# Latent attention: turned rope rows as extra columns of the query weight, the shared rope key turned once, query and key heads alternating

### What does this kernel compute?

```python
def rms_norm_2(t, gain):
    y = t * lax.rsqrt(jnp.mean(t * t, axis=-1, keepdims=True) + NORM_EPS)
    return y * gain

def apply_rope_tail(t, cos, sin):
    head, tail = t[..., :-MLA_ROPE], t[..., -MLA_ROPE:]
    tr = tail.reshape(tail.shape[:-1] + (2, 2, ROPE_AXIS_PAIRS))
    x1, x2 = tr[..., 0, :], tr[..., 1, :]
    c, s = cos[:, None], sin[:, None]
    rot = jnp.stack([x1 * c - x2 * s, x2 * c + x1 * s], axis=-2).reshape(tail.shape)
    return jnp.concatenate([head, rot], axis=-1)

def mla_queries(c_q, cq_gain, w_uq, q_gain, rope):
    q = (rms_norm_2(c_q, cq_gain) @ w_uq).reshape(b, n, MLA_HEADS, MLA_QK)
    q = rms_norm_2(q, q_gain)
    return apply_rope_tail(q, rope[0], rope[1])    # context: no rope

def mla_keys_values(c_kv, k_rope, ckv_gain, w_ukv, k_gain, rope):
    kv = (rms_norm_2(c_kv, ckv_gain) @ w_ukv).reshape(b, n, MLA_HEADS, MLA_NOPE + MLA_V)
    k_nope, v = kv[..., :MLA_NOPE], kv[..., MLA_NOPE:]
    k_r = jnp.broadcast_to(k_rope[:, :, None, :], (b, n, MLA_HEADS, MLA_ROPE))
    k = rms_norm_2(jnp.concatenate([k_nope, k_r], axis=-1), k_gain)
    return apply_rope_tail(k, rope[0], rope[1]), v
```

### What does the change do?

The query weight gets 32 more columns per head, so that the raw product also yields the partner of every rope row (rows 96 to 127). One VectorE operation then multiplies the tile by the gain and by a table that holds ones, cosines and signed sines. The key side turns the shared rope key once per layer: a product places it and its partners in 64 rows, VectorE multiplies by gain and table, and a second product adds the halves and writes the sum to both places. The scores of x tokens contract over all 128 rows, and the sum over them finishes the turn of the query. The product with the fixed matrix for each head and three VectorE operations for each head go away; the last multiplication by the inverse root stays. Heads are walked in the order query 0, key 0, query 1, key 1 and so on, and the key's square of the rope rows is made once per layer.

```diff
+HEADS = [h + kind * MLA_H for h in range(MLA_H) for kind in range(2)]
...
-        plan.block(L + "uq", t["w_uq"][l], 2, MLA_H * MLA_QK)
-        plan.block(L + "ukv", t["w_ukv"][l], 1, MLA_H * (MLA_QK + MLA_V))
+        plan.block(L + "uq", t["w_uq"][l], 2, MLA_H * P)
+        plan.block(L + "ukv", t["w_ukv"][l], 1, MLA_H * (P + MLA_V))
-        raw(0)
-        for i in range(n):
-            if i + 1 < n:
-                raw(i + 1)
+        raw(HEADS[0])
+        for at_head, i in enumerate(HEADS):
+            if at_head + 1 < n:
+                raw(HEADS[at_head + 1])
-            plan.tile(f"{L}rx{i}", "dve")
...
+        TURN, KR_AT, FOLD = ROPE[:, 0:2 * S], ROPE[0:MLA_ROPE, 2 * S:2 * S + P], ROPE[:, 2 * S + P:2 * S + 2 * P]
...
-        KRB, KRG = PS[0:MLA_QK, 4, :], A[0:MLA_QK, 10240:10752]
+        KRB, KRF, KRG, KRM = PS[:, 4, :], PS[:, 5, :], A[:, 10240:10752], A[:, 10752:11264]
...
-            return dense_units(lambda h, c: b["MQ"][0:MLA_QK, h, c:c + P],
-                               lambda h, c, n: b["MK"][0:MLA_QK, h, c:c + n],
+            return dense_units(lambda h, c: b["MQ"][0:P if c < S else MLA_QK, h, c:c + P],
+                               lambda h, c, n: b["MK"][0:P if c < S else MLA_QK, h, c:c + n],
...
                     if i < MLA_H:
                         for k in range(2):
-                            mm = pe.matmul(bank[0:MLA_QK, 0:T], Wq[:, k, hd * MLA_QK:hd * MLA_QK + MLA_QK],
-                                           b["CQ"][:, k, 0:T], start=(k == 0), stop=(k == 1))
+                            mm = pe.matmul(bank[:, 0:T], Wq[:, k, hd * P:hd * P + P], b["CQ"][:, k, 0:T],
+                                           start=(k == 0), stop=(k == 1))
                     else:
-                        mm = pe.matmul(bank[0:MLA_QK, :], Wk[:, 0, hd * MLA_QK:hd * MLA_QK + MLA_QK],
-                                       b["CKV"][:, 0, :], start=True, stop=True)
+                        mm = pe.matmul(bank, Wk[:, 0, hd * P:hd * P + P], b["CKV"][:, 0, :], start=True, stop=True)
                     mm.then_inc(tile_ready, 1)
                 pe.matmul(KRB, KR_AT, b["KR"], start=True, stop=True).then_inc(rope_key, 1)
-                raw(0)
-                for i in range(2 * MLA_H):
-                    if i + 1 < 2 * MLA_H:
-                        raw(i + 1)
+                raw(HEADS[0])
+                for n, i in enumerate(HEADS):
+                    if n + 1 < 2 * MLA_H:
+                        raw(HEADS[n + 1])
+                    if n == 0:
+                        pe.wait_ge(rope_key_scaled, 2 * l + 1)
+                        pe.matmul(KRF, FOLD, KRM, start=True, stop=True).then_inc(rope_key, 1)
                     Ti = T if i < MLA_H else 512
                     bank = open_tile(f"{L}ss{i}")
-                    pe.wait_ge(ml_sq, c["ml"] + i + 1)
-                    pe.matmul(bank[0:MLA_QK, 0:Ti], ONES[0:MLA_QK, 0:MLA_QK], SQ[0:MLA_QK, i % 2, 0:Ti], start=True,
-                              stop=True).then_inc(tile_ready, 1)
-                    bank = open_tile(f"{L}rx{i}")
-                    pe.wait_ge(freed["dve"], plan.freed[f"{L}raw{i}"][1])
-                    src = b["MQ"][0:MLA_QK, i, 0:S] if i < MLA_H else b["MK"][0:MLA_QK, i - MLA_H, 0:S]
-                    pe.matmul(bank[0:MLA_QK, 0:S], ROT, src, start=True, stop=True).then_inc(tile_ready, 1)
+                    pe.wait_ge(ml_sq, c["ml"] + n + 1)
+                    pe.matmul(bank[:, 0:Ti], ONES[0:MLA_QK, :], SQ[0:MLA_QK, n % 2, 0:Ti], start=True, stop=True
+                              ).then_inc(tile_ready, 1)
                 c["ml"] += 2 * MLA_H
                 for j in range(4):
                     bank = open_tile(f"{L}mv{j}")
                     pe.matmul(bank, b["CKV"][:, 0, j * P:j * P + P],
-                              Wk[:, 0, MLA_H * MLA_QK:MLA_H * MLA_QK + 512], start=True, stop=True
+                              Wk[:, 0, MLA_H * P:MLA_H * P + 512], start=True, stop=True
...
-                def square(i):
+                def square(n):
+                    i = HEADS[n]
                     Ti = T if i < MLA_H else 512
                     M = MLA_QK if i < MLA_H else MLA_NOPE
-                    if MLA_H <= i < MLA_H + 2:
-                        act.wait_ge(rope_key, l + 1)
-                        act.wait_ge(tile_ready, plan.tile_at[f"{L}ss{i - 2}"] + 1)
-                        act.activation(SQ[MLA_NOPE:MLA_QK, i % 2, :], KRB[MLA_NOPE:MLA_QK, :], ACT.Square)
-                    act.activation(SQ[0:M, i % 2, 0:Ti], bank(f"{L}raw{i}")[0:M, 0:Ti], ACT.Square).then_inc(ml_sq, 1)
+                    if n == 1:
+                        act.wait_ge(rope_key_scaled, 2 * l + 1)
+                        act.activation(SQ[MLA_NOPE:MLA_QK, 1, :], KRB[MLA_NOPE:MLA_QK, :], ACT.Square)
+                    act.activation(SQ[0:M, n % 2, 0:Ti], bank(f"{L}raw{i}")[0:M, 0:Ti], ACT.Square).then_inc(ml_sq, 1)
                 square(0)
-                for i in range(2 * MLA_H):
-                    if i + 1 < 2 * MLA_H:
-                        square(i + 1)
+                for n, i in enumerate(HEADS):
+                    if n + 1 < 2 * MLA_H:
+                        square(n + 1)
                     Ti = T if i < MLA_H else 512
-                    if i >= 2:
-                        act.wait_ge(ml_done, c["ml"] + i - 1)
-                    inverse_root(f"{L}ss{i}", R[0:MLA_QK, i % 2, 0:Ti], 1.0 / MLA_QK, Ti, MLA_QK
-                                 ).then_inc(ml_rstd, 1)
+                    if n >= 2:
+                        act.wait_ge(ml_done, c["ml"] + n - 1)
+                    inverse_root(f"{L}ss{i}", R[:, n % 2, 0:Ti], 1.0 / MLA_QK, Ti).then_inc(ml_rstd, 1)
                 c["ml"] += 2 * MLA_H
...
                 def head(i):
-                    return b["MQ"][0:MLA_QK, i, :] if i < MLA_H else b["MK"][0:MLA_QK, i - MLA_H, :]
-
-                def scale(i):
+                    return b["MQ"][:, i, :] if i < MLA_H else b["MK"][:, i - MLA_H, :]
+
+                def scale(n):
+                    i = HEADS[n]
                     Ti = T if i < MLA_H else 512
                     name = f"{L}raw{i}"
-                    dve.wait_ge(ml_sq, c["ml"] + i + 1)
-                    gain = vec(f"mq_{l}" if i < MLA_H else f"mk_{l}")[0:MLA_QK]
+                    dve.wait_ge(ml_sq, c["ml"] + n + 1)
                     if i < MLA_H:
-                        dve.tensor_scalar(head(i)[:, 0:Ti], bank(name)[0:MLA_QK, 0:Ti], gain, None, ALU.mult
-                                          ).then_inc(freed["dve"], 1)
+                        dve.scalar_tensor_tensor(out=head(i)[:, 0:Ti], in0=bank(name)[:, 0:Ti], scalar=vec(f"mq_{l}"),
+                                                 in1=TURN[:, 0:Ti], op0=ALU.mult, op1=ALU.mult
+                                                 ).then_inc(freed["dve"], 1)
                     else:
-                        dve.scalar_tensor_tensor(out=head(i), in0=bank(name)[0:MLA_QK, :], scalar=gain, in1=KRG,
+                        dve.scalar_tensor_tensor(out=head(i), in0=bank(name), scalar=vec(f"mk_{l}"), in1=KRG,
                                                  op0=ALU.mult, op1=ALU.add).then_inc(freed["dve"], 1)
-                def rotate(i):
+                def normalise_head(n):
+                    i = HEADS[n]
                     Ti = T if i < MLA_H else 512
-                    name = f"{L}rx{i}"
                     own(f"{L}raw{i}")
-                    tmp, x = TMP[0:MLA_QK, i % 2, 0:S], head(i)
-                    dve.tensor_tensor(tmp, SIN, bank(name)[0:MLA_QK, 0:S], ALU.mult).then_inc(freed["dve"], 1)
-                    own(name)
-                    step(dve.tensor_tensor(x[:, 0:S], x[:, 0:S], COS, ALU.mult))
-                    step(dve.tensor_tensor(x[:, 0:S], x[:, 0:S], tmp, ALU.add))
-                    dve.wait_ge(ml_rstd, c["ml"] + i + 1)
-                    dve.tensor_tensor(x[:, 0:Ti], x[:, 0:Ti], R[0:MLA_QK, i % 2, 0:Ti], ALU.mult).then_inc(ml_done, 1)
-                dve.wait_ge(rope_key, l + 1)
-                dve.tensor_scalar(KRG, KRB, vec(f"mk_{l}")[0:MLA_QK], None, ALU.mult).then_inc(rope_key_scaled, 1)
-                dve.wait_ge(rope_key_scaled, l + 1)
+                    dve.wait_ge(ml_rstd, c["ml"] + n + 1)
+                    x = head(i)[:, 0:Ti]
+                    dve.tensor_tensor(x, x, R[:, n % 2, 0:Ti], ALU.mult).then_inc(ml_done, 1)
+                dve.wait_ge(rope_key, 2 * l + 1)
+                dve.scalar_tensor_tensor(out=KRM, in0=KRB, scalar=vec(f"mk_{l}"), in1=TURN, op0=ALU.mult, op1=ALU.mult
+                                         ).then_inc(rope_key_scaled, 1)
                 scale(0)
-                for i in range(2 * MLA_H):
-                    if i + 1 < 2 * MLA_H:
-                        scale(i + 1)
-                    rotate(i)
+                dve.wait_ge(rope_key, 2 * l + 2)
+                dve.tensor_copy(KRG, KRF).then_inc(rope_key_scaled, 1)
```

(40 more changed lines are left out.)

### What did one profiled run look like?

How to read it: one execution, slowest core, us unless ns; L and a number is a source line. 1 busy time by engine, 2 the same in 40 slices (tenths; PEclk the granted TensorE clock), 3 DMA queues, 4 the chain that set the end, 5 groups by cost and what they waited for, 6 DMA issues and landing times.

```text
span 2044.4 us, 29235 instructions
## 1 busy us (share of the span) xinstructions
PE 1917.1 (94%) x11470; PEld 1512.5 (74%) x11470; DVE 1208.2 (59%) x2121; ACT 906.6 (44%) x1554; POOL 104.0 (5%) x156
## 2 busy tenths in 40 slices
PE   7989888998799999999999999999899999999999
PEld 7859854444677754578877888888777547999999
DVE  5657643233722368658885765666743476666665
ACT  5454421213563566742333532332374576445543
POOL 0000002221000000001000000010000000000000
PEclk9979899999899899999999999999999999999999
DMA  9616699999242100136653444555632012545553
GB/s 313 211 37 226 225 382 402 401 402 362 89 143 79 34 1 21 63 118 212 196 175 130 139 145 136 173 194 192 205 103 97 22 42 79 178 157 165 186 183 127
DMA packets 210824, 344.68 MB, mean 169 GB/s; under 512 B 13760, under 2 KB 158400, under 8 KB 209408
## 3 DMA queue, kind: packets, MB, share of 16 engines
q1 hardware_dynamic: 188592, 284.06, 40.5%
q0 software_dynamic: 21952, 57.97, 8.2%
q10 hardware_dynamic: 144, 0.79, 0.1%
HBM read 392.04 MB, written 1.05 MB: 192 GB/s over the span
## 4 chain that ended last, share of the span: by engine, by line
PE 76%; DVE 9%; DMA 7%; ACT 4%; issue 3%; SPq 0%; DVEq 0%; ACTq 0%
PE PS L844 19%; PE PS L846 19%; PE PS L845 19%; DMA A<-in_w_exp 4%; PE PS L951 3%; PE PS L1161 2%; PE PS L967 2%; DVE CR L1800 2%; PE PS L979 2%; ACT CR L1384 2%; PE PS L957 1%; DMA ring<-in_w_exp 1%; PE PS L1314 1%; PE PS L1189 1%; PE PS L1144 1%
## 5 line engine op out<-in xcount | busy, mean ns | idle before, releaser
L1800 DVE TENSOR_TENSOR CR<-ring,CR 128x1024 fp32r<-128x1024 f32 x328 | 400.3, 1222 | 339.2 <-ACT CR L1384 329.1
L844 PE MATMUL PS<-HX,CR 128*128 128x256 f32 (+1 forms) x1496 | 505.5, 338 | 29.8 <-DVE HX L1849 14.3
L845 PE MATMUL PS<-HX,CR 128*128 128x256 f32 (+1 forms) x1496 | 494.7, 331 | 0.0
L846 PE MATMUL PS<-HX,CR 128*128 128x256 f32 (+1 forms) x1496 | 494.5, 331 | 0.0
L1384 ACT ACTIVATE CR<-ring 128x1024 fp32r<-128x1024 f32 x328 | 344.2, 1050 | 269.2 <-PE PS L846 267.0
L844 PEld LDWEIGHTS PS<-HX,CR 128*128 128x128 f32 x1496 | 288.2, 193 | 66.4 <-issue 39.9
L844 PE MATMUL PS<-AR,CR 128*128 128x256 f32 (+1 forms) x960 | 319.2, 333 | 8.4 <-DVE AR L1912 8.4
L845 PE MATMUL PS<-AR,CR 128*128 128x256 f32 (+1 forms) x960 | 318.2, 331 | 0.0
L846 PE MATMUL PS<-AR,CR 128*128 128x256 f32 (+1 forms) x960 | 318.1, 331 | 0.0
L845 PEld LDWEIGHTS PS<-HX,CR 128*128 128x128 f32 x1496 | 288.4, 193 | 29.6 <-issue 4.6
L846 PEld LDWEIGHTS PS<-HX,CR 128*128 128x128 f32 x1496 | 287.9, 192 | 25.1
(11 more groups left out here) (270 smaller groups left out, 2496.4 us busy)
## 6 DMA issues: line engine op xcount, KB each, us to landing
ring<-in_w_in SPq DMA_DIRECT2D x66, 1024.0 KB, 5.3
ring<-in_ffn_w SPq DMA_DIRECT2D x64, 1024.0 KB, 5.4
LC<-in_w_mod POOLq DMA_DIRECT2D x48, 512.0 KB, 4.2
BR<-in_w_mod POOLq DMA_DIRECT2D x48, 512.0 KB, 3.6
A<-in_w_exp SPq DMA_DIRECT2D x14, 1536.0 KB
SCR<-in_w_exp SPq DMA_DIRECT2D x12, 1536.0 KB
ring<-in_w_out SPq DMA_DIRECT2D x12, 1024.0 KB, 5.2
ring<-in_w_exp SPq DMA_DIRECT2D x8, 1536.0 KB
```

The lines of the kernel that those rows point to most:

```text
L844: pe.matmul(bank, wh, xh, start=start, stop=False)
L845: pe.matmul(bank, wh, xl, start=False, stop=False)
L846: return pe.matmul(bank, wl, xh, start=False, stop=stop)
L1800: dve.tensor_tensor(lo, src, hi, ALU.subtract).then_inc(lo_done, 1)
```

### What were the times without the change?

| | |
|---|---|
| Time, median of 3 runs | 2043.77 us (2041.7 to 2047.24) |
| Profiled execution, its own time | 2046.5 us |
| Span of its profile | 2044.4 us |
| TensorE busy | 1917.1 us, 94% |
| VectorE busy | 1208.2 us, 59% |
| ScalarE busy | 906.6 us, 44% |
| Chain that ended last, by engine | PE 76%, DVE 9%, DMA 7%, ACT 4% |

### What was expected?

Bounds were TensorE in layer 0 and, after the change, ScalarE in layer 1. Savings of 8.9 and 9.5 us, 18.4 together, off 2043.8 gave a forecast of 2025.5 us, range 2019 to 2032.

### What happened to the run time?

New time over old: 0.992, so faster.

The changed kernel takes 2028.5 us (median of 6 runs, 2028.18 to 2033.14) against 2044.58 us of the kernel before in the same set (6 runs, 2041.7 to 2047.24): a ratio of 0.992, 95% interval 0.991 to 0.993, or 14 to 18 us less. The span of the profiled execution falls from 2044.4 to 2026.3 us.

The account below looks back on a forecast made before the run.

Parts of the forecast that it names:

- TensorE as the pace of layer 0 before the change: Layer 0 stage, old kernel: TensorE sets the pace, 3.01 us per query head; stage 50.4 us.
- VectorE as the limit of layer 1 before the change: Layer 1 stage: VectorE, busy 38.0 us around it, is the limit until it loses three of five operations per head.
- Layer 0 at TensorE's pace afterwards: Layer 0 stage, changed kernel: sixteen heads take 34.4 us of TensorE, the stage 41.5 instead of 50.4, 8.9 us less.
- More output rows and a longer contraction cost no time: Both stages and score products: wider output rows cost no column time; contracting over 128 rows instead of 96 keeps the columns.
- ScalarE sets the end in layer 1: Layer 1 stage, changed kernel: ScalarE's 28.8 us plus 3.5 of start and tail, 32.5 instead of 42.0, 9.5 us less.
- The longer weight and the later release of its slot hide behind the attention: Longer query weight and later release of its ring slot should hide behind the attention following the stages.
- Half the TensorE clock in these stages: Strongest way to slower: waiting TensorE gets half clock, stages 141 us instead of 92.4, time about 2092; slower chance 0.02.

### Why was the prediction right?

The forecast was 2025.5 us, 18.4 us less (its sum gives 2025.4), within 2019 to 2032. Measured were 2028.5 us, and 18.8 us less in the two latent attention stages.

- **Main cause: the turn of each head left TensorE and VectorE at the same time.** With query and key heads already alternating, layer 0 takes 47.51 us with both the turn product and the three VectorE operations in, 47.62 with the product alone in, 47.31 with the VectorE operations alone in, and 41.30 with neither. A pair of heads (one query, one key) takes 5.25, 5.16, 5.28 and 4.29 us. Taking one away buys at most 0.2 us of the stage; taking both buys 6.2 us. In layer 1 the four stages are 42.46, 37.53, 42.44 and 32.32: VectorE holds first (4.9 us), TensorE next (5.2 us), and leaving out the product alone is again worth nothing. (What was put back were operations of the same count and columns, next to the changed arithmetic. No result needs theirs, and yet with either put back layer 0 is as long as with both, so the shorter chain of steps in each head is not what makes the gain there.)
- **TensorE as the pace of layer 0 before the change: half right.** The prediction took 3.01 us of TensorE for a query and said no pace for the keys. Queries did go at 3.01 us, but the keys went at VectorE's 2.62 us, where TensorE's products fill 2.15. With the heads alternating a pair needs 5.16 us of TensorE and 5.24 of VectorE. The total came out because the change takes work from both.
- **VectorE as the limit of layer 1 before the change: right.** With its operations put back alone, the stage took 42.44 us, against 42.02 before the change.
- **Layer 0 at TensorE's pace afterwards: right.** TensorE's products were added up to 34.4 us for sixteen heads and 41.5 us for the stage; a pair takes 4.29 us, eight of them 34.3, and the stage 41.30.
- **More output rows and a longer contraction cost no time: right.** A raw query product takes 1.71 us with 128 output rows and took 1.72 with 96. The first eight instructions of the score products in layer 1 take 3.70 us with a contraction over 128 rows and took 3.70 over 96. The Trainium skill, TensorE: Matmul & The Clock Gate, section "Why this matters for your kernels", has a single product over 32 rows of contraction take the time of one over 128; the trace agrees for 96 and 128.
- **ScalarE sets the end in layer 1: wrong, and luck that the stage came out at 32.32 us for 32.5.** The prediction added 28.8 us of ScalarE and 3.5 us of start and tail (32.3, which it put at 32.5). A second square of every query head gave ScalarE eight more squares of 0.36 us, and the stage stayed at 32.32 us. TensorE's products fill 3.01 us of each 3.17 us pair, TensorE is busy for 30.88 us of the stage, and putting the turn product back alone raised the stage by 5.2 us. So TensorE sets the pace within 0.16 us of a pair; whether those 0.16 us are a loop across ScalarE and TensorE or a wait for VectorE stays open. The prediction itself put TensorE's products of this stage at about 29 us, above its 28.8 for ScalarE, and did not compare the two. Two misjudged terms cancelled: ScalarE is busy for 27.15 us of that stage, not 28.8, and what eight pairs of 3.17 us leave over, start and tail, is 7.0 us instead of 3.5. ScalarE's operations there add up to 29.2 us, so about 2 us of them overlap; before the change they added up to 30.1 and it was busy for 29.46. The Trainium skill, ScalarE: Activation LUTs, section "What ACT_TABLE_LOAD costs", has back-to-back activations overlap by about 93 ns; the trace agrees (Exp starts at 1644.25 with 0.63 us and the square behind it at 1644.78, 0.10 us early).
- **The longer weight and the later release of its slot hide behind the attention: nothing speaks against it.** The first score products start 0.72 us behind ScalarE's hand-over, as before. The stretch behind layer 1 is 362.88 us against 361.68, but with the old weight and the heads alternating it is 362.97.
- **Half the TensorE clock in these stages: did not happen.** The granted clock is 1.00 in both stages, and TensorE is busy for 40.23 of 41.30 and 30.88 of 32.32 us.
- **The alternating order carries little.** In the kernel before it alone, with one square of the rope rows in place of two, took 2.85 us off layer 0 and added 0.44 to layer 1. Undoing both in the changed kernel costs 1.44 us in layer 0 and gains 0.24 in layer 1. Of the 1.44, 1.20 lie where ScalarE squares the rope rows twice in mid-stage, which the old order asks for.

The stages show 18.8 us, the spans 18.1 and the medians 16.1. The profiled execution of the kernel before was 1.9 us slower than its median, which is most of the gap. That kernel varies from 2041.7 to 2047.24 us between executions, and what varies was not traced run by run.

### What carries over to other kernels?

Where two engines are both nearly full per unit of work (here 5.16 and 5.24 us of a pair), work that is taken from one of them buys next to nothing, and work taken from both buys it all; so add up each engine per unit before crediting a change, and look for forms that leave both at once, such as columns added to a weight. An order that mixes long and short units helped while different engines limited the two kinds (2.85 us in layer 0 before the change); once TensorE limited both, a query and a key took 4.30 us in either order. A busy share near 90% does not prove that an engine sets the pace: here ScalarE was busy for 14.20 of 15.90 us, and more work on it cost nothing. A stage that ends when forecast does not prove the reason either; an operation without use put into each unit, on one engine at a time, tests it.

### What did the runs show of the hardware that was not expected?

The changed kernel with the heads in the old order lost 5.4 us in a stretch that it shares with all the others, between its two stages; 4.2 of them lie in the last 70 us of it, ahead of the second attention of layer 1. TensorE waits for ScalarE there and then goes on, first in that run, then in the changed kernel:

```profile
1576.64 2.05 PE L1264 MATMUL PS<-SQ,CST 128*128 128x512 f32 x2 [2.68 <-ACT SQ L1669]
...
1578.69 0.42 PE L843 MATMUL PS<-HX,CR 128*128 128x256 f32 x1
1578.91 0.42 PE L844 MATMUL PS<-HX,CR 128*128 128x256 f32 x1
...
1586.09 0.39 PE L1282 MATMUL PS<-LC,A 128*128 128x128 f32 x2
```

```profile
1576.27 1.10 PE L1264 MATMUL PS<-SQ,CST 128*128 128x512 f32 x2 [2.67 <-ACT SQ L1669]
...
1577.33 0.28 PE L843 MATMUL PS<-HX,CR 128*128 128x256 f32 x1
1577.44 0.28 PE L844 MATMUL PS<-HX,CR 128*128 128x256 f32 x1
...
1582.95 0.39 PE L1282 MATMUL PS<-LC,A 128*128 128x128 f32 x2
```

Busy times and granted clock behind the wait, in the same order, in stretches of 5 us (the granted clock is the third figure from the end):

```profile
1577.00:1582.00 5.00, 5.00 (x19) 3.97 (x19) 2.05 (x4) 4.91 (x6) 0.00 (x0) 0.50 0.67 202
1582.00:1587.00 5.00, 5.00 (x38) 4.76 (x38) 0.00 (x0) 0.92 (x3) 0.00 (x0) 0.93 0.04 11
1587.00:1592.00 5.00, 5.00 (x20) 3.40 (x20) 0.69 (x1) 0.00 (x0) 0.00 (x0) 0.75 0.00 0
```

```profile
1578.00:1583.00 5.00, 5.00 (x44) 5.00 (x43) 0.75 (x1) 4.11 (x5) 0.00 (x0) 1.00 0.70 213
1583.00:1588.00 5.00, 5.00 (x26) 3.55 (x26) 0.69 (x1) 0.38 (x1) 0.00 (x0) 1.00 0.00 0
1588.00:1593.00 5.00, 4.13 (x13) 1.89 (x13) 0.69 (x1) 1.28 (x1) 0.00 (x0) 0.58 0.00 0
```

Both runs have TensorE wait for 2.7 us. In one of them the clock is then granted at its lower level (0.50, 1.2 of 2.4 GHz), and products of 256 columns follow each other after 0.21 to 0.22 us; in the other it stays at 1.00, and they follow after 0.11 to 0.12 us. From the restart to the next group of products it is 9.45 us in one and 6.68 in the other. Later in the stretch the clock falls in both runs. So the same instructions with the same wait ahead got either level, and this one drop cost 2.8 us, more than undoing the order of the heads did (1.2 us in the two stages). What decides between the levels was not found. With executions of one kernel 5.5 us apart, a single time cannot tell kernels apart by 3 us here; lengths of stages from the trace can.
